# Final sums of a hybrid attention and MoE step: the residual add moved to POOL, a partial sum moved to VectorE, the norm two tiles later

## The chip, the cores and the metric

The kernel runs on one core of one Trainium2 chip. The metric is device time in microseconds (us) of one execution. Before the change it is 1516.88 us, the median of three runs (1515.74, 1516.88 and 1521.16).

## The reference

The reference is one layer of a diffusion backbone for 128 context tokens and 1024 latent tokens of width 1024: a norm, gated linear attention beside windowed attention, an output projection with a gated residual, then a mixture of 64 experts with a gated residual, and a last norm. The change lies in the end alone:

```python
routed = jnp.einsum('tef,efd->td', h * gates[..., None].astype(h.dtype), wd)
shared = (jax.nn.silu(xt @ swg) * (xt @ swu)) @ swd
...
xl = xl + g2 * moe(modulate(rms_norm(xl, norm_ffn_g[l]), sh2, sc2), *moe_p)
...
y_sample = rms_norm(xl, final_norm_g)
```

The shared expert has been added to the residual earlier. What is left for the end is: sum the routed outputs of a token, multiply the sum by the gate `g2`, add it to the residual, and apply the last norm.

## The kernel before

The 1152 tokens are 9 tiles (`NT`) of 128 rows, 1024 columns each, everything in 32-bit floats. Function `experts` runs the routed experts block by block and adds every block's rows into four partial sums per token in device memory. Its last part, which the change touches, is the **final sums**, tile by tile:

- **SP** (`load`, L2243) brings the four partial sums of a tile into on-chip memory (SBUF), 512 KB each, into a ring of `NB` = 6 tiles that lies where the expert weights were; so the trace calls these buffers `w_exp`. Partial sums 0 and 2 of the first four tiles are loaded first, then 1 and 3 of those tiles, then the row of final norm weights (`fg`, in the trace `own_gu<-in_final_g`), then tiles 4 to 8, all four each (in the order 0, 2, 1, 3). A tile from 6 on waits until its place in the ring is free (L2263).
- **TensorE (PE)** adds partial sums by multiplying with an identity matrix and accumulating in PSUM. For the left 512 columns (`ps_low`) it adds all four; for the right 512 columns (`ps_high`) it adds partial sums 1 and 3. That is six matmuls of 128x512 a tile: two in `add_early` (L2388), and L2399 (high) and L2402 (low) twice each. For tiles from 3 on, `add_early(t)` waits for VectorE to be done with tile t-3.
- **VectorE (DVE)** adds partial sums 0 and 2 of the right half itself (`pair`, L2517, both inputs in SBUF). `total(t)` then adds this to `ps_high` (L2524), multiplies `ps_low` by the gate (L2526), multiplies the right half by the gate (L2528, both inputs in SBUF) and adds the result `r` to the residual `x1` (L2530, both inputs in SBUF). `norm(t)` takes a reciprocal of 128x1 (L2536) and scales the tile (L2538, a SCALAR_TENSOR_TENSOR with both tensors in SBUF). VectorE's queue is written out by hand: `pair(t)`, `total(t)`, `norm(t-1)`, and so on; the pairs of tiles 0 to 3 come ahead of all totals.
- **ScalarE (ACT)** squares and sums the tile after its residual add (L2468) and takes the root (L2470); `norm(t)` waits for it.
- **POOL** gathers and scatters rows for the experts and has nothing to do in the final sums.
- **SP** stores each tile when its norm is done (L2268), behind all loads in the same queue.

`r` and `fg` lie in the buffers named `own_gu`, the gate in `g_rows`, the residual in `x`. In an earlier stage of the kernel (output projection and routing) POOL already adds a product to the residual with the same instruction and shape (`add_shared`, L1892), while VectorE builds routing tables (L2023, L2025).

Of the kernel before, what the change touches and what calls it, by code (L numbers as in the profile page):

```python
# [8 lines left out]
ALU = mybir.AluOpType  # L9
# [4 lines left out]
D = 1024  # L14
KD = D // P
NT = 9
# [21 lines left out]
def cond_of(t):  # L38

    return 0 if t == 0 else 1  # L40
# [2074 lines left out]
def experts(nc, dram, keep):  # L2115
# [6 lines left out]
    with ExitStack() as ctx:  # L2122
# [6 lines left out]
        def sem(name):  # L2129
            return nc.alloc_semaphore(name)  # L2130
# [10 lines left out]
        s, h, hT = ([buf[:, SMALL_AT + (2 * k + i) * FF:SMALL_AT + (2 * k + i + 1) * FF] for i in range(2)] for k in range(3))  # L2141
# [7 lines left out]
        H = D // 2  # L2149
        NS = 4  # L2150
        NB = 3 * NW // NS
        FIRST = 4
        OPEN = 3
        sums = w[:].rearrange("p (t s) n -> p t s n", s=NS)
        r = [own_gu[0][:, i, :] for i in range(2)]
# [3 lines left out]
        ps_high = [ps_x[:, 0:H], ps_x[:, H:D], ps("ps_high7", [P, H])[:]]  # L2159
# [14 lines left out]
            sem("low7_done"), sem("high7_done"), sem("pair7_done"), sem("g7_done"), sem("x7_done"), sem("ssq7_done"),  # L2174
            sem("std7_done"), sem("rstd7_done"), sem("out7_done"))
        stored, all_down = sem("stored"), sem("all_down")

        def fours(eng, body):

# [8 lines left out]

        def first(i):
            return isinstance(i, int)  # L2190

        def expert_of(eng, b, half):

# [77 lines left out]
        @block.gpsimd  # L2271
        def _(pool):
            def gather(k, b):
                pool.tensor_copy(gi[k][:], keep["tab"][:, b, 0:1]).then_inc(gi_done, 1)  # L2274
                pool.wait_ge(gi_done, b + 1 - X_EARLY)
                pool.sem_inc(passed, 1)
                pool.indirect_dma_start(out=x[k], out_offset=None, in_=dram["h2"],
                                        in_offset=bass.IndirectOffsetOnAxis(ap=gi[k][:], axis=0),
                                        bounds_check=T - 1, oob_is_err=False).then_inc(x_in[k], 16)

            for k in range(X_EARLY, 4):
                pool.memset(x[k], 0.0).then_inc(x_clear, 1)
                pool.wait_ge(x_clear, k + 1 - X_EARLY)
                gather(k, k)

            def body(i):
                for k in range(4):
                    b = i * 4 + k

                    pool.wait_ge(xT_done, b + 1)  # L2290
                    pool.wait_ge(gate_kept, b + 1)
                    pool.sem_inc(passed, 1)
                    gather(k, b + 4)
                    if not first(i):

                        pool.wait_ge(y_out[k], i * 16)
                        pool.sem_inc(passed, 1)
                    if not (first(i) and k < 2):

                        pool.wait_ge(y_out[(k + 2) % 4], (i + k // 2) * 16)  # L2300
                        pool.sem_inc(passed, 1)
                    pool.tensor_copy(si[k][:], keep["tab"][:, b, 1:2]).then_inc(si_done, 1)
                    pool.wait_ge(si_done, b + 1)
                    pool.wait_ge(y_act, b + 1)
                    pool.wait_ge(y_dve, b + 1)
                    pool.sem_inc(passed, 1)
                    pool.indirect_dma_start(out=dram["y"][k % 2], out_offset=bass.IndirectOffsetOnAxis(ap=si[k][:], axis=0),  # L2307
                                            in_=y[k], in_offset=None,
                                            bounds_check=2 * SUM_ROWS - 1, compute_op=ALU.add).then_inc(y_out[k], 16)

            last, before = fours(pool, body)
            for k in range(4):
                pool.wait_ge(x_in[k], before + (16 if k < X_EARLY else 32))

        @block.tensor
        def _(pe):
# [75 lines left out]
            for t in range(NT):  # L2392
                if t >= OPEN:

                    pe.wait_ge(g_done, 2 * (t - 2))
                    add_early(t)
                for i in (1, 3):
                    pe.wait_ge(sum_in[t % NB][i], 16 * (t // NB + 1))
                    up = pe.matmul(ps_high[t % 3], keep["ident"][:], sums[:, t % NB, i, H:D], start=(i == 1), stop=(i == 3))  # L2399
                    if i == 3:  # L2400
                        up.then_inc(high_done, 1)
                    low = pe.matmul(ps_low[t % 3], keep["ident"][:], sums[:, t % NB, i, 0:H], start=False, stop=(i == 3))  # L2402
                low.then_inc(low_done, 1)
# [23 lines left out]
        @block.scalar  # L2427
        def _(act):
            nc.scalar.preload_act_table_set("silu_and_others")

            def copy(out, in_):
                return act.activation(out, in_, ACT.Copy)  # L2432

            move_x(act, copy, xT_act, 0, 0, 0, False)

            def own_down(b, wait):

                e = expert_of(act, b, 1)
                act.wait_ge(w_ready, e + 1)
                if wait:  # L2440
                    act.wait_ge(down_done, b)
                copy(own_d[:], w[:, (e % NW) * 3 + 2, :]).then_inc(own_d_done, 1)

            def body(i):
                for k in range(4):
                    b, par = i * 4 + k, k % 2
                    act.wait_ge(gu_done, b + 1)
                    if not (first(i) and k < 2):

                        act.wait_ge(h_done, b - 1)  # L2450
                    act.activation(s[par], ps_g[par][:, 0:FF], ACT.Silu).then_inc(silu_done, 1)  # L2451
                    move_x(act, copy, xT_act, 0, 1 - par, b + 1, not (first(i) and k == 0))
                    if not (first(i) and k == 0):
                        move_y(act, copy, y_act, 0, (k + 3) % 4, b - 1, stores_before(i, k))
                    act.wait_ge(hT_done, b + 1)
                    if not (first(i) and k < 2):
                        act.wait_ge(down_done, b - 1)
                    copy(hT[par], ps_h[:, 0:P]).then_inc(hT_kept, 1)
                    own_down(b, not (first(i) and k == 0))

            last, before = fours(act, body)
            move_y(act, copy, y_act, 0, 3, last, before)
            nc.scalar.preload_act_table_set("sqrt_and_others")
            for t in range(NT):
                act.wait_ge(x_done, t + 1)
                if t >= 1:
                    act.wait_ge(ssq_done, t)
                act.activation(junk, keep["x1"][:, t, :], ACT.Square, accum_out=ssq[:, t:t + 1]).then_inc(ssq_done, 1)  # L2468
                act.wait_ge(ssq_done, t + 1)
                act.activation(std[:, t:t + 1], ssq[:, t:t + 1], ACT.Sqrt, scale=1.0 / D, bias=keep["eps"][:]).then_inc(std_done, 1)  # L2470

        @block.vector
        def _(dve):
# [45 lines left out]
            def total(t):  # L2519
                s = sums[:, t % NB, :, H:D]  # L2520
                g2 = keep["g2"][:, cond_of(t), :]
                dve.wait_ge(high_done, t + 1)
                dve.wait_ge(pair_done, t + 1)
                dve.tensor_tensor(r[t % 2][:, H:D], ps_high[t % 3], s[:, 2, :], ALU.add).then_inc(g_done, 1)  # L2524
                dve.wait_ge(low_done, t + 1)
                dve.tensor_tensor(r[t % 2][:, 0:H], ps_low[t % 3], g2[:, 0:H], ALU.mult)  # L2526
                dve.wait_ge(g_done, 2 * t + 1)
                dve.tensor_tensor(r[t % 2][:, H:D], r[t % 2][:, H:D], g2[:, H:D], ALU.mult).then_inc(g_done, 1)  # L2528
                dve.wait_ge(g_done, 2 * t + 2)
                dve.tensor_tensor(keep["x1"][:, t, :], keep["x1"][:, t, :], r[t % 2], ALU.add).then_inc(x_done, 1)  # L2530

            def norm(t):
                dve.wait_ge(std_done, t + 1)
                if t == 0:
                    dve.wait_ge(fg_in, 16)
                dve.reciprocal(rstd[:, t:t + 1], std[:, t:t + 1]).then_inc(rstd_done, 1)  # L2536
                dve.wait_ge(rstd_done, t + 1)
                dve.scalar_tensor_tensor(out=keep["x1"][:, t, :], in0=keep["x1"][:, t, :], scalar=rstd[:, t:t + 1], in1=fg,  # L2538
                                         op0=ALU.mult, op1=ALU.mult).then_inc(out_done, 1)
# [3 lines left out]
            for t in range(NT):  # L2543
                if t >= FIRST:
                    pair(t)
                total(t)
                if t >= 1:
                    norm(t - 1)
            norm(NT - 1)


# [145 lines left out]
```

## Time and profile before

| | us |
|---|---|
| median of three runs | 1516.88 |
| lowest, highest run | 1515.74, 1521.16 |
| profiled execution, its own time | 1514.84 |
| its span in the trace | 1512.8 |
| busy over the span: PE, VectorE, ScalarE, POOL | 1444.6, 734.1, 530.9, 529.7 |
| first load of the final sums issued | 1442.29 |
| first total on VectorE | 1462.65 |
| last norm begins | 1507.55 |

The span is what the trace covers; the execution's own time is 2.0 us longer. Times in the rows count from the span's start. PE is busy for 95% of the whole span, but that is a mean over many stages; the final sums are the last 70 us. A row of the timeline has the start, the duration, the engine, the line, the operation, what it writes and reads, the shapes and a count; what stands in brackets is idle time of the engine just before it, and what ended that. Consecutive instructions of VectorE overlap by some 0.08 us in these rows: the next one begins a little before the last one's recorded end.

### The profile page before, as it was taken

The numbers are of one execution on the slowest core, as the hardware profiler recorded it, in microseconds if no ns is written. First come the engines' busy times: TensorE is split into PE (matmuls) and PEld (weight loads), VectorE is DVE, ScalarE is ACT, GpSimd is POOL, SyncE is SP. The second block draws the span as 40 slices with busy tenths as digits, with TensorE's granted clock in tenths as the row PEclk, the third lists the DMA queues.
The fourth block names the chain that finished last, engine by engine and source line by source line (L and its number), as shares of the span: only waits on it lengthen the run. The fifth ranks groups of instructions, "written<-read, shape, count | busy, mean of one in ns | idle before, by whom it ended". The sixth has DMA issues, their size and how long they took to land. (4 is left out here: it accounts for less than half of the span.)

```text
span 1512.8 us, 29310 instructions
## 1 busy us (share of the span) xinstructions
PE 1444.6 (95%) x9083; PEld 860.0 (57%) x9084; DVE 734.1 (49%) x1624; ACT 530.9 (35%) x1258; POOL 529.7 (35%) x587
## 2 busy tenths in 40 slices
PE   7999999999799989999998999999999999999876
PEld 3564688888646644555454555555555555555422
DVE  2400054552577742667864444443444444444438
ACT  3410166443166741121101434343333343433312
POOL 0001135355154211111113455554555555555500
PEclk9999999999899989999999999999999999999979
DMA  9991002100194037003005999999999999996498
GB/s 342 393 361 53 21 5 54 50 15 19 59 362 146 2 75 313 28 28 126 8 1 211 315 340 316 340 334 344 347 327 336 334 323 325 270 246 138 72 327 339
DMA packets 114116, 304.29 MB, mean 201 GB/s; under 512 B 14365, under 2 KB 33649, under 8 KB 113277
## 3 DMA queue, kind: packets, MB, share of 16 engines
q1 hardware_dynamic: 88126, 217.11, 38.4%
q0 software_dynamic: 25920, 86.27, 23.2%
q8 instruction: 42, 0.69, 0.2%
q14 instruction: 28, 0.22, 0.0%
HBM read 233.27 MB, written 81.20 MB: 208 GB/s over the span
## 5 line engine op out<-in xcount | busy, mean ns | idle before, releaser
L2360 PE MATMUL ps_g<-w_exp,mix 128*64 x1408 | 325.9, 385 | 4.4 <-DVE mix L2411 3.3
L2363 PE MATMUL ps_g<-own_gu,mix 128*64 128x256 f32 x1408 | 326.0, 385 | 0.0
L2307 POOL DMA_INDIRECT sum_rows<-mix,scatter_row x88 | 190.9, 2169 | 218.1 <-DVE mix L2419 198.6
L2360 PEld LDWEIGHTS ps_g<-w_exp,mix 128*64 128x64 f32 x1408 | 187.1, 138 | 105.9 <-issue 8.7
L2363 PEld LDWEIGHTS ps_g<-own_gu,mix 128*64 128x64 f32 x1408 | 187.0, 138 | 0.0
L2332 PE MATMUL ps_y<-w_exp,mix 128*64 x352 | 171.6, 610 | 2.3 <-ACT own_d L2432 2.3
L2333 PE MATMUL ps_y<-own_d,mix 128*64 128x512 f32 x352 | 171.6, 610 | 0.0
L650 PE MATMUL ps_f<-late,hT 128*128 128x256 f32 x624 | 140.9, 382 | 0.0
L2480 DVE COPY own_gu<-w_exp 128x2048 f32 x89 | 109.3, 1228 | 63.0 <-issue 43.7
L650 PEld LDWEIGHTS ps_f<-late,hT 128*128 128x128 f32 x624 | 117.2, 191 | 17.2 <-issue 1.5
L2432 ACT ACTIVATE own_d<-w_exp 128x1024 f32 x88 | 93.2, 1059 | 36.6 <-issue 34.5
L2502 DVE SCALAR_TENSOR_TENSOR mix<-mix,ps_g 128x128 f32<-128x128 f32 x88 | 30.6, 347 | 145.8 <-ACT mix L2451 145.8
L2432 ACT ACTIVATE mix<-ps_y 128x512 f32<-128x512 f32 x88 | 52.5, 597 | 119.0 <-PE ps_y L2333 117.7
L2419 DVE COPY mix<-ps_y 128x512 f32<-128x512 f32 x88 | 60.9, 692 | 58.3 <-PE ps_y L2333 56.9
L2432 ACT ACTIVATE mix<-ps_x 128x512 f32<-128x512 f32 x89 | 53.1, 597 | 69.8 <-PE ps_x L2324 69.0
L2451 ACT ACTIVATE mix<-ps_g 128x128 f32<-128x128 f32 x88 | 24.4, 277 | 151.6 <-PE ps_g L2363 147.6
L2332 PEld LDWEIGHTS ps_y<-w_exp,mix 128*64 128x64 f32 x352 | 41.2, 137 | 63.9 <-issue 53.4
L2411 DVE COPY mix<-ps_x 128x512 f32<-128x512 f32 x89 | 61.5, 691 | 32.3 <-PE ps_x L2324 32.3
L1881 POOL TENSOR_TENSOR h<-h,w_exp 128x1024 f32<-128x1024 f32 x9 | 21.1, 2344 | 142.3 <-DVE h L1933 111.7
L897 POOL TENSOR_TENSOR pr<-qkT,fac 128x192 f32<-128x192 f32 x48 | 34.5, 749 | 99.0 <-PE ps_a L691 79.9
L1690 PE MATMUL ps_o<-w_exp,mix 128*128 128x512 f32 x144 | 65.3, 607 | 3.6 <-DMA w_exp<-in_w_out 2.8
L2274 POOL COPY gather_row<-tab 128x1 int32 (+1 forms) x90 | 65.2, 724 | 0.2
(366 smaller groups left out, 2526.9 us busy)
## 6 DMA issues: line engine op xcount, KB each, us to landing
w_exp<-in_exp_w_gate SPq DMA_DIRECT2D x64, 512.0 KB, 3.8
w_exp<-in_exp_w_up SPq DMA_DIRECT2D x64, 512.0 KB, 4.7
w_exp<-in_exp_w_down SPq DMA_DIRECT2D x64, 512.0 KB, 5.6
sum_rows<-mix SPq DMA_DIRECT2D x10, 2048.0 KB, 18.5
w_exp<-sum_rows SPq DMA_DIRECT2D x36, 512.0 KB, 14.7
ada_ring<-in_w_ada SPq DMA_DIRECT2D x8, 2048.0 KB, 12.1
wring<-in_w_ada SPq DMA_DIRECT2D x6, 1024.0 KB
h_rows<-h SPq DMA_DIRECT2D x9, 512.0 KB, 2.6
```

Of the source, the lines that this page charges most:

```text
L650: last = pe.matmul(fill_bank(k), hT[:, j, t * P:(t + 1) * P], keep["late_half"](half)[:, j, :], start=(j == 0), stop=(j == KD - 1))
L1690: last = pe.matmul(ps_o[:, n, :], rows_of, wo[:, j, n * 512:(n + 1) * 512], start=(j == 4), stop=(j == 3))
L2274: pool.tensor_copy(gi[k][:], keep["tab"][:, b, 0:1]).then_inc(gi_done, 1)
L2307: pool.indirect_dma_start(out=dram["y"][k % 2], out_offset=bass.IndirectOffsetOnAxis(ap=si[k][:], axis=0), in_=y[k], in_offset=None, bound ...
L2332: pe.matmul(ps_y[0:HALF, cols], hT[par][:, 0:HALF], w[:, slot * 3 + 2, cols], start=True, stop=True)
L2333: last = pe.matmul(ps_y[HALF:P, cols], hT[par][:, HALF:P], own_d[:, cols], start=True, stop=True)
L2360: pe.matmul(ps_g[par][0:HALF, 0:2 * FF].rearrange("p (k f) -> p k f", k=2), xT[par][:, j * P:j * P + HALF], w[:, bass.ds(slot * 3, 2), ff] ...
L2363: last = pe.matmul(ps_g[par][HALF:P, 0:2 * FF].rearrange("p (k f) -> p k f", k=2), xT[par][:, j * P + HALF:(j + 1) * P], own_gu[par][:, :, ...
L2411: copy(xT[par][:, half * 512:(half + 1) * 512], ps_x[:, half * 512:(half + 1) * 512]).then_inc(done, 1)
L2419: copy(y[k][:, half * 512:(half + 1) * 512], ps_y[:, half * 512:(half + 1) * 512]).then_inc(done, 1)
L2432: return act.activation(out, in_, ACT.Copy)
L2480: dve.tensor_copy(own_gu[par][:], w[:, bass.ds((e % NW) * 3, 2), :]).then_inc(own_gu_done, 1)
```

## The change

Four edits, all in `experts`:

1. POOL adds the residual of tiles 0 to 7, after the last scatter, each when VectorE's second multiply of the tile is done. For tile 8 VectorE still does it.
2. For odd tiles VectorE adds partial sum 1 of the right half (both inputs in SBUF) in place of a matmul of PE.
3. `norm` runs two tiles behind `total` rather than one.
4. `total(t)` waits, from tile 2 on, for POOL's add of tile t-2, since the two `r` buffers alternate; ScalarE waits for POOL's add, and for tile 8 for VectorE's.

```diff
+        def by_dve(t):
+
+            return t % 2 == 1
...
+            for t in range(NT - 1):
+
+                pool.wait_ge(g_done, 2 * t + 2)
+                pool.tensor_tensor(keep["x1"][:, t, :], keep["x1"][:, t, :], r[t % 2], ALU.add).then_inc(x_done, 1)
...
-                    up = pe.matmul(ps_high[t % 3], keep["ident"][:], sums[:, t % NB, i, H:D], start=(i == 1), stop=(i == 3))
+                    if i == 3 or not by_dve(t):
+                        up = pe.matmul(ps_high[t % 3], keep["ident"][:], sums[:, t % NB, i, H:D], start=(i == 1 or by_dve(t)), stop=(i == 3))
...
-                act.wait_ge(x_done, t + 1)
+                if t < NT - 1:
+                    act.wait_ge(x_done, t + 1)
+                else:
+                    act.wait_ge(x_last, 1)
...
+                if by_dve(t):
+                    dve.wait_ge(sum_in[t % NB][1], 16 * (t // NB + 1))
+                    dve.wait_ge(pair_done, t + 1)
+                    dve.tensor_tensor(s[:, 2, :], s[:, 2, :], s[:, 1, :], ALU.add).then_inc(third_done, 1)
+                    dve.wait_ge(third_done, t // 2 + 1)
                 dve.wait_ge(high_done, t + 1)
                 dve.wait_ge(pair_done, t + 1)
+                if t >= 2:
+
+                    dve.wait_ge(x_done, t - 1)
...
-                dve.wait_ge(g_done, 2 * t + 2)
-                dve.tensor_tensor(keep["x1"][:, t, :], keep["x1"][:, t, :], r[t % 2], ALU.add).then_inc(x_done, 1)
+                if t == NT - 1:
+                    dve.wait_ge(g_done, 2 * t + 2)
+                    dve.tensor_tensor(keep["x1"][:, t, :], keep["x1"][:, t, :], r[t % 2], ALU.add).then_inc(x_last, 1)
...
-                if t >= 1:
-                    norm(t - 1)
+                if t >= 2:
+                    norm(t - 2)
+            norm(NT - 2)
             norm(NT - 1)
```

VectorE's order before, around tile 5 (L2517 pair, L2524 to L2530 total, L2536 and L2538 the norm of tile 4):

```order
L2517 TENSOR_TENSOR w_exp<-w_exp 128x512
L2524 TENSOR_TENSOR own_gu<-ps_high,w_exp 128x512
L2526 TENSOR_TENSOR own_gu<-ps_h,g_rows 128x512
L2528 TENSOR_TENSOR own_gu<-own_gu,g_rows 128x512
L2530 TENSOR_TENSOR x<-x,own_gu 128x1024
L2536 RECIPROCAL mix<-mix 128x1
L2538 SCALAR_TENSOR_TENSOR x<-x,mix,own_gu 128x1024
```

Here tile 5 costs seven instructions, the add of 1024 columns (L2530) among them.

VectorE's order now, around tile 5 (the lines of the changed file: L2530 pair, L2538 the third partial sum, L2545 to L2549 total, L2558 and L2560 the norm of tile 3):

```order
L2530 TENSOR_TENSOR w_exp<-w_exp 128x512
L2538 TENSOR_TENSOR w_exp<-w_exp 128x512
L2545 TENSOR_TENSOR own_gu<-ps_high,w_exp 128x512
L2547 TENSOR_TENSOR own_gu<-ps_h,g_rows 128x512
L2549 TENSOR_TENSOR own_gu<-own_gu,g_rows 128x512
L2558 RECIPROCAL mix<-mix 128x1
L2560 SCALAR_TENSOR_TENSOR x<-x,mix,own_gu 128x1024
```

The 1024-wide add has left the tile, a 512-wide add has come in on odd tiles, and the norm is that of one tile earlier.

POOL's queue now, behind its last scatter (L2312):

```order
L2312 DMA sum_rows<-mix,scatter_row 2560x1024
L2185 UNCONDITIONAL_BRANCH
L2184 REGISTER_ALU
L2184 COMPARE_AND_BRANCH
L2187 TENSOR_LOAD mix
L2187 ISA x2
L2188 TENSOR_LOAD mix
L2188 ISA x2
L2318 REGISTER_ALU x2
L2322 TENSOR_TENSOR x<-x,own_gu 128x1024 x8
```

The eight adds are new; before, the queue ended with the row ahead of them.

VectorE's end of the program now, from the second multiply of tile 8 on:

```order
L2549 TENSOR_TENSOR own_gu<-own_gu,g_rows 128x512
L2552 TENSOR_TENSOR x<-x,own_gu 128x1024
L2558 RECIPROCAL mix<-mix 128x1
L2560 SCALAR_TENSOR_TENSOR x<-x,mix,own_gu 128x1024
L2558 RECIPROCAL mix<-mix 128x1
L2560 SCALAR_TENSOR_TENSOR x<-x,mix,own_gu 128x1024
L2558 RECIPROCAL mix<-mix 128x1
L2560 SCALAR_TENSOR_TENSOR x<-x,mix,own_gu 128x1024
```

Three norms (tiles 6, 7 and 8) now stand behind the last add, where two stood before.

## Rows read from the trace of the kernel before

**Rows 1.** Chain that ended last, from 1440 us: start us, us, what.
```profile
1458.20 12.30 DMA own_gu<-in_final_g
...
1505.85 1.16 ACT own_gu L2468 x2
```
**Rows 2.** Timeline of VectorE, tile 4, up to the pair of tile 5.
```profile
1480.89 0.68 DVE L2517 TENSOR_TENSOR w_exp<-w_exp 128x512 f32<-128x512 f32 x1
1481.68 0.69 DVE L2524 TENSOR_TENSOR own_gu<-ps_x,w_exp 128x512 f32<-128x512 f32 x1
1482.29 0.68 DVE L2526 TENSOR_TENSOR own_gu<-ps_g,g_rows 128x512 f32<-128x512 f32 x1
1482.89 0.68 DVE L2528 TENSOR_TENSOR own_gu<-own_gu,g_rows 128x512 f32<-128x512 f32 x1
1483.61 1.22 DVE L2530 TENSOR_TENSOR x<-x,own_gu 128x1024 f32<-128x1024 f32 x1
1484.75 0.16 DVE L2536 RECIPROCAL mix<-mix 128x1 f32<-128x1 f32 x1
1484.94 1.28 DVE L2538 SCALAR_TENSOR_TENSOR x<-x,mix,own_gu 128x1024 f32<-128x1024 f32 x1
1486.14 0.69 DVE L2517 TENSOR_TENSOR w_exp<-w_exp 128x512 f32<-128x512 f32 x1
```
**Rows 3.** SP's last load, its time to landing, and DMA traffic from 1459 to 1496 us.
```profile
1481.63 1.07 SPq L2243 DMA_DIRECT2D w_exp<-sum_rows  x1
...
w_exp<-sum_rows SPq DMA_DIRECT2D x1, 512.0 KB, 14.9
...
DMA packets 4154, 15.15 MB, mean 410 GB/s; under 512 B 460, under 2 KB 460, under 8 KB 4151
```
**Rows 4.** Timeline of POOL, the stage of projection and routing: its residual adds.
```profile
744.93 3.09 POOL L1892 TENSOR_TENSOR x<-x,w_exp 128x1024 f32<-128x1024 f32 x1 [30.25 <-DVE w_exp L1992]
...
790.65 2.34 POOL L1892 TENSOR_TENSOR x<-x,w_exp 128x1024 f32<-128x1024 f32 x1 [9.34 <-DVE w_exp L1992]
```
**Rows 5.** Timeline of VectorE beside the first of these adds, and later, beside none.
```profile
743.64 1.22 DVE L1992 TENSOR_TENSOR w_exp<-ps_o,g_rows 128x1024 f32<-128x1024 f32 x1
744.77 1.05 DVE L2023 TENSOR_TENSOR w_exp<-iota,w_exp 128x864 bf16<-128x864 f32 x1
745.74 3.37 DVE L2025 TENSOR_TENSOR w_exp<-iota,w_exp 128x1024 bf16<-128x1024 f32 x1
...
787.45 1.22 DVE L2025 TENSOR_TENSOR w_exp<-iota,w_exp 128x1024 bf16<-128x1024 f32 x1
```
**Rows 6.** Timeline of VectorE: the total of tile 0, the second multiply of tile 3.
```profile
1462.65 0.69 DVE L2524 TENSOR_TENSOR own_gu<-ps_x,w_exp 128x512 f32<-128x512 f32 x1 [3.43 <-PE ps_x L2399]
...
1464.12 0.68 DVE L2528 TENSOR_TENSOR own_gu<-own_gu,g_rows 128x512 f32<-128x512 f32 x1
...
1477.64 0.68 DVE L2528 TENSOR_TENSOR own_gu<-own_gu,g_rows 128x512 f32<-128x512 f32 x1
```
**Rows 7.** Timeline of PE: two matmuls of tile 1, the last one of tile 8.
```profile
1463.31 1.02 PE L2399 MATMUL ps_x<-w_exp,ident 128*128 128x512 f32 x2
1464.17 1.02 PE L2402 MATMUL ps_g<-w_exp,ident 128*128 128x512 f32 x2
...
1500.22 1.02 PE L2402 MATMUL ps_h<-w_exp,ident 128*128 128x512 f32 x2
```
**Rows 8.** Timeline of VectorE, the end.
```profile
1503.87 0.68 DVE L2528 TENSOR_TENSOR own_gu<-own_gu,g_rows 128x512 f32<-128x512 f32 x1
...
1507.35 0.16 DVE L2536 RECIPROCAL mix<-mix 128x1 f32<-128x1 f32 x1 [0.15 <-ACT mix L2470]
1507.55 1.28 DVE L2538 SCALAR_TENSOR_TENSOR x<-x,mix,own_gu 128x1024 f32<-128x1024 f32 x1
```
**Rows 9.** Stretches of different granted clock: us, busy time (count) by engine, PEclk, DMA share, GB/s.
```profile
1454.14:1457.56 3.42, 2.92 (x4) 1.12 (x4) 0.69 (x1) 0.00 (x0) 0.00 (x0) 0.50 1.03 422
1457.56:1505.35 47.79, 41.96 (x98) 18.16 (x96) 40.84 (x56) 11.55 (x24) 0.00 (x0) 1.00 0.99 396
```

More of the change, by code:

```diff
@@ L2176, in experts @@
         stored, all_down = sem("stored"), sem("all_down")
+        x_last, third_done = sem("x7_last"), sem("third7_done")
         def fours(eng, body):
```

## The prediction

> **What bounds the kernel now.** Read the chain of waits first, because the share of busy time is a mean over stages: PE's 95% says nothing about the last 70 us. From the arrival of the final norm's weights (1458.20 + 12.30 = 1470.50 us) the chain runs through VectorE's lines, tile after tile, and leaves it only for the last square and root on ScalarE [rows 1]. So the final sums end when VectorE ends. The timeline shows its loop without a gap: pair to pair takes 1486.14 - 1480.89 = 5.25 us [rows 2], for five tiles in a row.
>
> Two others are close behind. PE needs 0.86 us a matmul (1464.17 - 1463.31) and six a tile, 5.15 us; its last one ends at 1501.24 [rows 7], 2 us before VectorE's last total would need it. And SP's loads run at 410 GB/s without a break: four of 512 KB, 2.10 MB, a tile is 5.11 us, and the last load is issued at 1481.63 and lands 14.9 us later, at 1496.5 [rows 3]. So however fast VectorE becomes, it can win little here.
>
> **What the change does to VectorE alone.** Call E(t) the end of tile t's second multiply. Without the residual add the reciprocal follows the multiply by 0.60 (as other lines do in the row) instead of 1484.75 - 1482.89 = 1.86: -1.26 us a tile [rows 2]. The third partial sum on odd tiles costs what the pair costs from its start to the next line, 1481.68 - 1480.89 = 0.79 us [rows 2]. PE loses a matmul of 0.86 us on odd tiles, four in all, which nothing waits for as long as VectorE is behind. By these terms alone an even tile is 3.99 us and an odd one 4.78, and VectorE would wait for loads.
>
> **What POOL's add does to VectorE.** POOL's add of this shape takes 2.34 us when alone, 3.09 us at 744.93 [rows 4]. Beside the latter VectorE ran two operations that read two tensors from SBUF. The first, begun at 744.77, ended at 745.82, and POOL's add ended at 748.02, 2.20 us after it. The second, asked for at 745.74, took 3.37 us instead of 1.22 and ended at 749.11, 1.09 us after POOL's [rows 5]. So each waited for the other to finish, and won back 0.13 us of its start-up at a hand-over. Nothing of the two ran side by side. In the final sums the pair, the third partial sum, the second multiply and the norm's scaling all read two tensors from SBUF; the other two lines of a total read one from PSUM, and for those I take no waiting, as they come when POOL is done.
>
> What orders the two? POOL's add begins 0.07 us after the VectorE line it waits for (743.64 + 1.22 to 744.93) [rows 4, 5]. The norm's scaling comes 0.19 us after its reciprocal [rows 2], which is 0.11 us after E. POOL is ahead by 0.04 us, so I take it to go first: it ends at E + 0.07 + 2.34 = E + 2.41, and the scaling at E + 2.41 + 1.28 - 0.13 = E + 3.56, where without POOL it would end at E + 1.39. That is +2.17 us a tile. If the scaling goes first, POOL's add follows and the pair behind it waits the same 2.2 us: VectorE's queue is in order and its next line needs two SBUF inputs in either case, so the sum hardly depends on this.
>
> An even tile is thus 5.25 - 1.26 + 2.17 = **6.16 us**, an odd one **6.95 us**, against 5.25 before. The cover of POOL's add is 1.3 us of PSUM lines in a tile, but these stand behind the blocked line and can't be reached.
>
> **The start.** VectorE gains first. E(0) is 1464.12 + 0.68 = 1464.80 as before, since PE sets it [rows 6]. The third partial sum of tile 1 follows at once to 1465.40; POOL's add of tile 0, held by it, ends at 1465.40 + 2.34 - 0.13 = 1467.61. The multiply of tile 1, ready at 1466.71, waits for it: E(1) = 1467.61 + 0.55 = 1468.16. POOL then adds tile 1 from 1468.23 to 1470.57. Tile 2's high sum ends on PE at 1468.63 and its low one at 1469.5 (four and five matmuls of 0.86 after 1464.17, plus 1.02) [rows 7], so its multiply is ready at 1470.1, waits again, and E(2) = 1471.12. The norm's weights are there at 1470.50 [rows 1], and the norm of tile 0 now stands behind tile 2, so VectorE no longer waits for them. With POOL's third add the scaling ends at 1474.68, and tile 3 (third sum 0.79, then 0.61 and 0.60 to the multiply's start, and 0.68) gives E(3) = 1477.28. Before it was 1477.64 + 0.68 = 1478.32 [rows 6]: 1.04 us ahead.
>
> **The sum.** Tiles 4 to 8 are three even and two odd: 3 x 6.16 + 2 x 6.95 = 32.38, so E(8) = 1509.66, against 1503.87 + 0.68 = 1504.55 [rows 8]: 5.11 us late. Behind E(8) come the last add (to E + 1.26) and three norms at 1.39 us each, less overlap, ending at E + 5.43; before, two norms ended at 1507.55 + 1.28 = 1508.83, which is E + 4.28 [rows 8]. ScalarE's square and root of tile 8 take 1.5 us behind its add (1505.85 to 1507.35) [rows 1, 8] and are hidden by the norms of tiles 6 and 7. So +1.15 us more: **+6.3 us** in all. The last store is behind the last norm as before, and stores are 1.4 us apart, more than the 1.28 us that 512 KB need. SP's loads of tiles 6 to 8 wait for E(0) to E(2), none later than before. Against the profiled execution's 1514.84 that is 1521.1; that execution lies 2.0 us under the median, so I put it on the median: 1516.88 + 6.3 = **1523.2 us**, 0.41% slower. A measurement of this kernel can tell about 0.5%, 7.6 us, from no change; so this is within it, though with a sign.
>
> **A rule beside the rows.** The Trainium skill, "SBUF — State Buffer", section "Who interferes with whom", says that a VectorE instruction with two SBUF inputs contends with a GpSimd one that reads SBUF, and that the one that comes first holds the shared ports for its whole length while the other fully blocks. In kind the trace agrees (3.37 against 1.22 us). Taken literally nothing would be won back at a hand-over, and the sum would be that of the first rival; the 0.13 us of the rows decides for me.
>
> **Rivals.**
> - *Full hand-overs.* Nine waits would each cost 0.13 us more (one on POOL's first add, two on the multiplies of tiles 1 and 2, six on norms of tiles 0 to 5): +1.2, so +7.5 us, 1524.4. For it: POOL's spans are rough. Against: both ends in the rows show 0.13 or 0.14. Chance 0.10.
> - *No blocking here* (other side). If these operations ran beside POOL's add, VectorE would need 4 to 4.8 us a tile and wait for loads. The last lands at 1496.5; the two matmuls before it, fed 1.28 us earlier, and its own two put tile 8's low sum at about 1498.9, E(8) at 1500.2, the last norm at 1505.6: 3.2 us earlier than 1508.83, or 1513.7. Against it stands the 3.37 us, on the same kind of operands; for it, that the rows show other lines than these. Chance 0.10.
> - *PE's clock falls* (slower). The granted clock was 0.50 in stretches where PE had idled for loads, 1.00 from 1457.56 on, with PE busy 41.96 of 47.79 us [rows 9]. With fewer matmuls PE idles some 0.4 us here and there while it waits for loads. At half clock a matmul is 1.72 us, the 28 of tiles 4 to 8 last 48 us from 1473.6 to 1522, and VectorE's last total, due at 1507.8, would begin 13 us later: +19 us, 1536. It decides only from about 18 us of matmuls at half clock on, since PE is otherwise done by 1499. Chance 0.03.
>
> **How the numbers follow.** The forecast has the remaining 0.77. Its own size is uncertain by about 1.5 us (the hand-over, 0.13 or nothing, and the order in the first three tiles), and the three runs before differ by more, so I give 0.17 of it to times past +7.6 us. With half of the first rival and the third, slower by over 0.5% has 0.25. Faster by over 0.5% would need 7.6 us where even free overlap gives 3.2: 0.01. The rest, 0.74, is within 0.5%. The range is 1519 to 1527: the forecast and full hand-overs with 3 to 4 us for the spread of runs; it leaves out the other two rivals.
>
> **What would show it.** Right: POOL's eight adds at 2.34 us, the first near 2.9; VectorE's scaling at 3.4 us for the norms of tiles 0 to 5 and 1.28 for the last three (or, if it goes first, POOL at 3.6 and the pair near 2.9); multiplies of tiles 1 and 2 stretched; tiles 6.2 and 7.0 us apart; PE done near 1499 and idle. Wrong: scaling at 1.28 us and POOL at 2.34 us side by side, or tiles 5.1 us apart.

## The result, and the profile after

The changed kernel takes **1523.45 us** (median of 6 runs, 1523.19 to 1528.21), against 1516.72 us for the kernel before over the same period (6 runs, 1515.74 to 1521.16). The ratio is 1.0044, 95% interval 1.0031 to 1.0057: slower by 6.7 us or 0.44%. That is less than the half per cent that the prediction took for the least that can be told from no change, but the interval leaves no change out. The forecast was 1523.2 us.

The profiled execution of the changed kernel took 1526.46 us (span 1524.7), 3.0 us over its median, while that of before lay 1.9 us under this median. So their spans differ by 11.9 us and not by 6.7, and the difference has to be split by place before anything is read from it. E(t) is the end of tile t's second multiply, as in the prediction:

```
us                                      before    after   difference  predicted
last copy of y starts (combine done)   1442.10  1445.98     +3.9       (same code)
from there to E(0)                       22.70    24.45     +1.75       0
loop, E(0) to E(8)                       39.75    44.29     +4.54      +5.11
tail, E(8) to the end of the last norm    4.29     5.44     +1.15      +1.15
last norm's end to the end of the span    3.99     4.51     +0.52       0
```

The first two rows are code that the change doesn't touch; the last three, +6.2 us, are what it costs against this execution of the kernel before (why the start of that execution matters is said under e3_third_only). On VectorE an even tile (tile 4, from the end of tile 3) and an odd one (tile 5) now read so, in the timeline (start us, us, engine, line, operation, tile, shapes):

```profile
1482.93 3.39 DVE L2560 SCALAR_TENSOR_TENSOR x<-x,mix,own_gu 128x1024 f32<-128x1024 f32 x1
1486.25 0.68 DVE L2530 TENSOR_TENSOR w_exp<-w_exp 128x512 f32<-128x512 f32 x1
1487.02 0.69 DVE L2545 TENSOR_TENSOR own_gu<-ps_x,w_exp 128x512 f32<-128x512 f32 x1
1487.63 0.68 DVE L2547 TENSOR_TENSOR own_gu<-ps_g,g_rows 128x512 f32<-128x512 f32 x1
1488.22 0.68 DVE L2549 TENSOR_TENSOR own_gu<-own_gu,g_rows 128x512 f32<-128x512 f32 x1
1488.82 0.16 DVE L2558 RECIPROCAL mix<-mix 128x1 f32<-128x1 f32 x1
1489.02 3.40 DVE L2560 SCALAR_TENSOR_TENSOR x<-x,mix,own_gu 128x1024 f32<-128x1024 f32 x1
1492.33 0.68 DVE L2530 TENSOR_TENSOR w_exp<-w_exp 128x512 f32<-128x512 f32 x1
1493.12 0.69 DVE L2538 TENSOR_TENSOR w_exp<-w_exp 128x512 f32<-128x512 f32 x1
1493.84 0.69 DVE L2545 TENSOR_TENSOR own_gu<-ps_high,w_exp 128x512 f32<-128x512 f32 x1
...
1495.84 3.40 DVE L2560 SCALAR_TENSOR_TENSOR x<-x,mix,own_gu 128x1024 f32<-128x1024 f32 x1
```

Set against [rows 2], the residual add of 1.22 us is gone, and the norm's scaling has grown from 1.28 to 3.40 us. From scaling to scaling it is 6.09 us (even: 1489.02 - 1482.93) and 6.82 us (odd: 1495.84 - 1489.02), where the row before had 5.25. No row has idle time in front of it: the engine counts as busy while it waits. A wait of this kind is seen here only as a longer instruction.

POOL's adds in the timeline (the last column is POOL's idle time before, and what ended it):

```profile
1470.61 2.65 POOL L2322 TENSOR_TENSOR x<-x,own_gu 128x1024 f32<-128x1024 f32 x1 [21.36 <-DVE own_gu L2549]
1473.89 2.36 POOL L2322 TENSOR_TENSOR x<-x,own_gu 128x1024 f32<-128x1024 f32 x1 [0.63 <-DVE own_gu L2549]
...
1488.98 2.35 POOL L2322 TENSOR_TENSOR x<-x,own_gu 128x1024 f32<-128x1024 f32 x1 [3.74 <-DVE own_gu L2549]
```

The add of tile 4 begins at 1488.98, 0.04 us ahead of the scaling at 1489.02, and ends at 1491.33; the scaling ends at 1492.42, 1.09 us later. That is the pattern of [rows 5], where the blocked operation ended 1.09 us after POOL's. From tile 1 on the add runs at its lone speed (2.34 to 2.36 us), and VectorE does the waiting.

In the first tiles the multiplies pay: those of tiles 1 and 2 take 1.48 and 1.03 us instead of 0.68, as POOL's adds of tiles 0 and 1 end only at 1473.26 and 1476.25 (VectorE's timeline, tile 0's last two lines of the total, tile 1's third partial sum and the two multiplies):

```profile
1469.15 0.69 DVE L2547 TENSOR_TENSOR own_gu<-ps_g,g_rows 128x512 f32<-128x512 f32 x1 [0.27 <-PE ps_g L2412]
1469.75 0.68 DVE L2549 TENSOR_TENSOR own_gu<-own_gu,g_rows 128x512 f32<-128x512 f32 x1
1470.35 0.69 DVE L2538 TENSOR_TENSOR w_exp<-w_exp 128x512 f32<-128x512 f32 x1
...
1472.33 1.48 DVE L2549 TENSOR_TENSOR own_gu<-own_gu,g_rows 128x512 f32<-128x512 f32 x1
...
1475.76 1.03 DVE L2549 TENSOR_TENSOR own_gu<-own_gu,g_rows 128x512 f32<-128x512 f32 x1
```

And the end, which answers to [rows 8]: one add and three norms where there had been one add and two.

```profile
1514.04 0.68 DVE L2549 TENSOR_TENSOR own_gu<-own_gu,g_rows 128x512 f32<-128x512 f32 x1
1514.76 1.23 DVE L2552 TENSOR_TENSOR x<-x,own_gu 128x1024 f32<-128x1024 f32 x1
...
1516.09 1.28 DVE L2560 SCALAR_TENSOR_TENSOR x<-x,mix,own_gu 128x1024 f32<-128x1024 f32 x1
...
1517.48 1.28 DVE L2560 SCALAR_TENSOR_TENSOR x<-x,mix,own_gu 128x1024 f32<-128x1024 f32 x1
...
1518.88 1.28 DVE L2560 SCALAR_TENSOR_TENSOR x<-x,mix,own_gu 128x1024 f32<-128x1024 f32 x1
```

With POOL done, the scaling is 1.28 us again in the same program: the operation has not become dearer, it waits.

The +1.75 us ahead of E(0) has another cause. From the last copy of y to PE's first late matmul of tile 0 (the first of the sums of partial sums 1 and 3) both executions take the same, 17.68 us before (1459.78 - 1442.10) and 17.73 after (1463.71 - 1445.98); from there to E(0) it is 5.02 and 6.72 us. PE's timeline, before and after:

```profile
1459.78 1.12 PE L2399 MATMUL ps_x<-w_exp,ident 128*128 128x512 f32 x2 [1.72 <-DMA w_exp<-sum_rows]
```

```profile
1463.71 1.12 PE L2409 MATMUL ps_x<-w_exp,ident 128*128 128x512 f32 x2 [2.72 <-DMA w_exp<-sum_rows]
```

Stretches of different granted clock, after (us from the span's start; length, busy time and count of PE, its weight loads, VectorE, ScalarE, POOL; PE's clock as a share of full speed, DMA share, GB/s):

```profile
1458.00:1464.82 6.82, 3.36 (x7) 1.23 (x8) 1.38 (x2) 0.00 (x0) 0.00 (x0) 1.00 1.02 417
1464.82:1468.23 3.41, 3.41 (x6) 1.35 (x5) 0.05 (x1) 0.00 (x0) 0.00 (x0) 0.50 1.04 413
```

The granted clock was 0.50 (1.2 of 2.4 GHz) for 3.41 us just while PE made tile 0's late sums. In the trace of before such a stretch of 3.42 us came earlier, at 1454.14 [rows 9], and hid behind the loads. Ahead of both, PE had been busy about half of the time, with gaps while it waited for loads (3.36 of 6.82 us here, 1.63 of 3.41 us in before). Among all the profiled executions of this study, two had the late sums of tile 0 at full clock, before and e4_no_third, and they had the shortest starts, 22.70 and 22.56 us; in the other executions a half-clock stretch lay on them. The kernel e3_third_only has the start of before unchanged, and in its execution the start took 23.96 us. So the start varies by over 1 us with no change in the code, and single spans are better compared from E(0) on than as a whole.

### The profile page after: what moved, and what is told of

Its sections match the earlier page's. It is cut to its first block and busy times, and to the rows that moved or that the text cites. A ratio compares the mean times of both kernels' runs of the same rounds, so it can differ in the third digit from the quotient of the medians.

```text
span 1524.7 us, 29304 instructions
## 1 busy us (share of the span) xinstructions
PE 1442.8 (95%) x9075; PEld 859.0 (56%) x9076; DVE 741.0 (49%) x1620; ACT 531.3 (35%) x1258; POOL 547.6 (36%) x595
## 5 line engine op out<-in xcount | busy, mean ns | idle before, releaser
L2312 POOL DMA_INDIRECT sum_rows<-mix,scatter_row x88 | 188.3, 2139 | 220.4 <-DVE mix L2429 200.7
L210 POOL TENSOR_TENSOR mix<-mix,normg 128x512 f32<-128x512 f32 x9 | 11.4, 1268 | 153.3 <-ACT mix L365 153.3
```

## The experiments

The theory: POOL's add and a VectorE operation with two SBUF inputs run one after the other, so each tile gets most of the add's 2.34 us back in the scaling. The rivals: the later norm and its waits for POOL cost the time; the third partial sum does. "Loop" is E(0) to E(8), "tail" E(8) to the end of the last norm. Kernels e1 to e5_psum_first were run once each, beside one run of before on the same chip (1519.06 us, for e3_third_only a median of 1518.17), so their loops are read, not their times. The edits are shown shortened.

**e1_no_add.** POOL's add touches one column of each tile only; the residual of the other columns is left out for tiles 0 to 7.

```
-pool.tensor_tensor(x1[:, t, :],   x1[:, t, :],   r[t % 2],          ALU.add)
+pool.tensor_tensor(x1[:, t, 0:1], x1[:, t, 0:1], r[t % 2][:, 0:1],  ALU.add)
```

> The changed kernel with POOL adding one column of each tile instead of 1024 (the residual of the other columns of tiles 0 to 7 is left out). Call M the time from the end of tile 0's second multiply to the end of tile 8's: 39.75 us before, 44.29 us after the change. Theory (POOL's add and VectorE's two-input operations run one at a time): with the add gone the norm's scaling is 1.28 us everywhere, tiles come as fast as the loads (about 5.1 us), M about 35.5, the whole some 9 us below the changed kernel. Rival (the new order, the new waits or the third partial sum cost the time themselves): scaling still above 3 us or tiles still 6 us apart, M about 44.

Loop 34.34 us, tail 5.44, one run 1513.75 us. VectorE and POOL in the timeline:

```profile
1487.94 1.28 DVE L2560 SCALAR_TENSOR_TENSOR x<-x,mix,own_gu 128x1024 f32<-128x1024 f32 x1
1489.15 0.68 DVE L2530 TENSOR_TENSOR w_exp<-w_exp 128x512 f32<-128x512 f32 x1
1490.42 0.69 DVE L2545 TENSOR_TENSOR own_gu<-ps_x,w_exp 128x512 f32<-128x512 f32 x1 [0.59 <-PE ps_x L2409]
```

```profile
1487.92 0.19 POOL L2322 TENSOR_TENSOR x<-x,own_gu 128x1 f32<-128x1 f32 x1 [4.52 <-DVE own_gu L2549]
```

All the handshakes are still there, and the scaling is 1.28 us. So in the loop the waits and the later norm cost nothing; the add's length does, 9.95 us of loop. (The later norm has its cost in the tail, which stays at 5.44 us.) A miss is what bounds the loop then: I had put it at the loads, 5.11 us a tile, and the rows show VectorE waiting for PE, with the tiles behind tile 4 4.71 to 4.73 us apart, the mean of PE's 5.15 and 4.29 (six and five matmuls of 0.86).

**e2_fg_psum.** The norm's weights are spread by PE into PSUM, so that the scaling reads one input from SBUF and one from PSUM. A row of 4 KB is loaded for this; the 512 KB load stays.

```
-dve.scalar_tensor_tensor(out=x1[:, t, :], in0=x1[:, t, :], scalar=rstd, in1=fg, ...)
+dve.scalar_tensor_tensor(out=x1[:, t, :], in0=x1[:, t, :], scalar=rstd, in1=ps_y[:], ...)
+for n in range(2): pe.matmul(ps_y[:, cols(n)], ones, fg_row[:, cols(n)])
```

> The changed kernel with the final norm's weights in PSUM (spread there by two matmuls of one row), so that the norm's scaling reads one tensor from SBUF instead of two; queue orders are as they were. Theory (a VectorE operation blocks against POOL's add only by its second SBUF input): scaling 1.28 us beside an unstretched POOL add of 2.34 us; the pair or third sum behind it waits for the rest, about 0.9 to 1.1 us longer than 0.68; tiles about 4.9 and 5.7 us apart, M about 37. Rival (POOL's add slows whatever VectorE runs beside it, or both are held by writing SBUF): scaling stays above 3 us or POOL's add grows to above 3 us, M 43 or more.

Loop 37.54 us, steps 4.95 and 5.70. VectorE, and POOL's add beside it:

```profile
1488.55 1.28 DVE L2573 SCALAR_TENSOR_TENSOR x<-x,mix,ps_y 128x1024 f32<-128x1024 f32 x1
1489.75 1.68 DVE L2542 TENSOR_TENSOR w_exp<-w_exp 128x512 f32<-128x512 f32 x1
1491.53 0.69 DVE L2550 TENSOR_TENSOR w_exp<-w_exp 128x512 f32<-128x512 f32 x1
```

```profile
1488.52 2.36 POOL L2325 TENSOR_TENSOR x<-x,own_gu 128x1024 f32<-128x1024 f32 x1 [2.60 <-DVE own_gu L2561]
```

This is the sharpest test: the same operation of the same size, begun 0.03 us after POOL's add, takes 1.28 us beside it instead of 3.40. The pair behind it, with two SBUF inputs, then waits for POOL's end (1490.88) and ends 0.55 us later. What counts is where the operands lie, not POOL's work as such, nor DMA traffic; nor is it the writing, since the scaling writes SBUF in both kernels.

**e3_third_only.** The kernel before, with the third partial sum on VectorE and everything else left.

```
+if t % 2 == 1: dve.tensor_tensor(s[:, 2, :], s[:, 2, :], s[:, 1, :], ALU.add)
-pe.matmul(ps_high, ident, sums[t][1])        # odd tiles
```

> The kernel before with the third partial sum of odd tiles moved from PE to VectorE, and nothing else: VectorE adds all residuals, the norm runs one tile behind. Theory (VectorE sets the end, PE does not): tiles 3, 5 and 7 become 0.75 to 0.8 us longer, M about 42 against 39.75, the end 2.3 us later than before, PE's end some 3 us earlier and unused. Rival (PE's six matmuls of 5.15 us held VectorE back): M stays at 39.75 or falls.

Loop 41.08 us, +1.33 where 2.3 were expected, one run 1523.52. An odd tile cost +0.72 us (5.97 against 5.25), about as expected; tile 3 cost the same 0.72 and tile 1 0.35. But from E(1) to E(2) it took 4.45 us where before took 5.64. The norm of tile 0 stands in this stretch, and in before it waits 1.10 us for the norm's weights; here E(0) came 1.26 us later after the last copy of y, and the weights were there. The reciprocal of tile 0, before and here:

```profile
1470.60 0.16 DVE L2536 RECIPROCAL mix<-mix 128x1 f32<-128x1 f32 x1 [1.10 <-DMA own_gu<-in_final_g]
```

```profile
1477.13 0.15 DVE L2543 RECIPROCAL mix<-mix 128x1 f32<-128x1 f32 x1
```

So of the missing 1.0 us most is no gain of the third sum: the loop of 39.75 us has a wait of 1.2 us in it that came of an early E(0). With a start like that of e3_third_only the loop of before would be some 38.6 us (39.75 - 5.64 + 4.45, an estimate), and against that the third sum costs 2.5 us. By itself it costs VectorE time that it hasn't got.

**e4_no_third.** The changed kernel with PE's matmul put back on odd tiles.

```
-return t % 2 == 1
+return False
```

> The changed kernel without the third partial sum on VectorE: PE keeps its six matmuls on every tile. Theory: the blocking is untouched, every tile is 6.1 us, M about 42 (three odd tiles in the blocked stretch at 0.74 us each less), the whole about 2 us below the changed kernel. Rival (PE or the loads are what tiles wait for): tiles stay or become longer, since PE has more work.

Loop 42.59 us, every tile from 4 on 6.08 or 6.09 us, scaling 3.39 to 3.40. Of the changed kernel's +4.54 us of loop, 1.70 (44.29 - 42.59) are the third sum's. The other 2.84 are 0.84 a tile (6.09 against 5.25) on tiles 4 to 8, where the wait for POOL's add costs more than the move saved, less 1.4 us on tiles 1 to 3, where one norm fewer stands and the wait for the norm's weights is gone.

**e5_psum_first, e5_timed.** The changed kernel in another order: the two lines that read PSUM, for the next tile, stand right behind the multiply that starts POOL, and the norm of the tile before comes behind them.

```
 multiply(t)              # POOL's add of tile t starts here
+from_psum(t + 1)         # the two lines that read PSUM
-norm(t - 2)
+norm(t - 1)
```

> The changed kernel in another order on VectorE: behind the second multiply of a tile come the two PSUM lines of the next tile, then the norm, and the next tile's pair and third sum stand ahead of the multiply. Nothing is added or removed. Theory: the two PSUM lines (0.61 and 0.60 us) now run beside POOL's add, so the scaling waits about 1.0 us instead of 2.1, tiles about 4.9 and 5.7 us apart, M about 37, and one norm fewer stands behind the last add (last norm 4.3 us after tile 8's multiply instead of 5.4): 8 us below the changed kernel. Rival (POOL's add slows PSUM lines as well): the PSUM lines grow above 1 us and M stays above 43.

Loop 37.09 us, tail 4.29, one run 1516.12. VectorE, and POOL's add:

```profile
1491.12 0.68 DVE L2549 TENSOR_TENSOR own_gu<-ps_x,w_exp 128x512 f32<-128x512 f32 x1
1491.72 0.67 DVE L2551 TENSOR_TENSOR own_gu<-ps_g,g_rows 128x512 f32<-128x512 f32 x1
1492.32 0.14 DVE L2565 RECIPROCAL mix<-mix 128x1 f32<-128x1 f32 x1
1492.50 2.21 DVE L2567 SCALAR_TENSOR_TENSOR x<-x,mix,own_gu 128x1024 f32<-128x1024 f32 x1
```

```profile
1491.27 2.35 POOL L2322 TENSOR_TENSOR x<-x,own_gu 128x1024 f32<-128x1024 f32 x1 [2.36 <-DVE own_gu L2556]
```

The PSUM lines run at 0.68 us beside the add, and the scaling waits only for the 1.1 us that is left of it. The prediction said that this cover stands behind the blocked line "and can't be reached"; another order reaches it. Timed as a kernel of its own:

> The kernel of e5_psum_first, the order alone: timed. Theory: the loop is 37.1 us against 39.75 before, with the same tail of 4.3 us, so the time is 1.5 to 3 us under before, ratio 0.998 to 0.999; against the changed kernel, 8 to 9 us less. Rival (its look of 3 us under before was chance): no difference from before.

1518.18 us (12 runs) against 1518.3 (29 runs), ratio 0.9992, interval 0.9980 to 1.0005. The loop was 37.10 us, as in e5_psum_first, and so 2.65 us under that of before, but the runs show no difference that can be measured. What of it is lost is taken up below.

**e6_both.** e2_fg_psum and e5_psum_first together; the 512 KB load of the weights is dropped, since one row is enough.

> The changed kernel with both remedies: the norm's weights in PSUM and the two PSUM lines of the next tile behind the multiply, so that 2.7 us of lines with one SBUF input stand behind each of POOL's adds of 2.34 us; the 512 KB load of the weights is gone (a row of 4 KB is loaded instead). Theory: no VectorE line waits for POOL any more and VectorE's own 4.0 and 4.8 us a tile are below PE's mean of 4.72 and the loads; M about 34.5 to 35.5, last norm 4.3 us after the last multiply, the time about 1512.5, 4 us below before and 11 below the changed kernel. Rival (POOL's add costs VectorE time in some other way too): M above 37 and no gain on before.

Loop 35.12 us as expected, tail 4.29; time 1516.74 us against 1518.17, ratio 0.9989 (0.9978 to 0.9999), 1.7 us instead of 4. PE's timeline at the start, and the clock there:

```profile
1460.64 3.54 PE L2409 MATMUL ps_y<-own_d,mix 1*128 1x512 f32 x4 [1.12 <-DMA own_d<-in_final_g]
1464.11 2.08 PE L2419 MATMUL ps_x<-w_exp,ident 128*128 128x512 f32 x2
```

```profile
1460.86:1467.68 6.82, 6.82 (x8) 2.22 (x8) 0.69 (x1) 0.00 (x0) 0.00 (x0) 0.50 1.03 412
```

PE waits for the row, spreads it at half clock for 3.54 us, and makes tile 0's late sums only then: the start takes 27.31 us. What the loop gained was largely lost ahead of E(0), by the added matmuls and the clock.

**e7_both_no_third.** e6_both with PE's matmul put back on odd tiles.

> The run with both remedies, and PE keeping all six matmuls (no third partial sum on VectorE). Theory: now PE is the bound, at 5.15 us a tile, M about 38, 3 us above the run with the third sum, whereas in the changed kernel taking it out saved 1.7 us of M. Rival (loads at 5.11 us a tile bind in both): M within 1 us of the run with the third sum.

Loop 39.16 us, 5.15 us a tile, PE's six matmuls; 1519.49 us, ratio 1.0012 (0.9998 to 1.0026). Here the third sum on VectorE is worth 4.0 us of loop, where in the changed kernel it cost 1.7: its sign hangs on which engine bounds the loop.

**e8_row_first, e9_spread_later.** Two ways to get e6_both's start back: the row is loaded first and spread while PE waits for the first sums, or the spreading matmuls stand behind tile 0's late ones.

```
 e8:  +sp.dma_start(fg_row, final_g)     # ahead of the first load of sums
      +spread()                          # ahead of add_early(0)
 e9:  +if t == 1: spread()               # behind tile 0's late matmuls
```

> The kernel of e6_both, with the one row of norm weights loaded ahead of the partial sums' loads and spread by PE ahead of its early matmuls. Theory (blocking sets the loop, and e6_both lost its gain because the row came late and PE spread it at half clock just ahead of tile 0's late matmuls): the loop, from the second multiply of tile 0 to that of tile 8, stays near 35 us; from the last copy of y to E(0) it takes 22.7 to 24.5 us again in place of 27.3; so the time is 1512.5 to 1514.5 us, ratio to before about 0.9965. Rival (the loop ends with loads and PE, and an earlier start is only paid back in the loop): loop 37 to 39 us, time as e6_both, 1516 to 1518.

> The kernel of e6_both with PE's two spreading matmuls moved behind tile 0's late matmuls; the row's load stays behind the first six loads. Theory: from the last copy of y to E(0) 22.7 to 24.5 us in place of 27.3, since nothing stands ahead of tile 0's late matmuls; tile 1's late sums come 1.7 to 3.5 us later, of which POOL's first add hides some 2, so the loop is 35 to 36.5 us; time 1513 to 1515.5, a little behind e8_row_first. Rival (start only paid back in the loop): loop 38 us, time as e6_both, 1516 to 1518.

e8_row_first: loop 35.12, start 24.99, tail 4.28; **1515.24 us** (12 runs) against 1518.3 (29 runs), ratio 0.9981 (0.9969 to 0.9993), faster by 2.9 us. The loop was as expected; the start was 0.5 us longer than the range given, the time 0.7 us above its range, and the gain 2.9 instead of 5 us, of which the start explains only a part. The rival, a start that is paid back in the loop, is out for this kernel: its loop is that of e6_both, with a start 2.3 us shorter. e9_spread_later: start 25.09, but loop 37.22 instead of 35 to 36.5, as tile 1's late sums stood behind the spreading (the steps to E(1) and E(2) are 1.2 and 0.9 us longer than in e8_row_first, the others as there); 1518.18 us, ratio 0.9995 (0.9983 to 1.0007), a miss. e8_row_first has the lowest ratio here, though its interval overlaps that of e6_both: with it PE's spreading stands ahead of the early sums, and PE still waits 2.71 us for the loads of tile 0's late ones, as its timeline shows.

```profile
1444.30 3.75 PE L2407 MATMUL ps_y<-own_d,mix 1*128 1x512 f32 x4 [1.91 <-DMA own_d<-in_final_g]
...
1460.10 1.17 PE L2419 MATMUL ps_x<-w_exp,ident 128*128 128x512 f32 x2 [2.71 <-DMA w_exp<-sum_rows]
```

**Do loops and times agree?** From E(0) to the end of the span before took 48.03 us. The kernels that were timed, with the start from the last copy of y, set against e3_third_only's 23.96 (the start of before with half clock on it, as all of these had). The column "sum, loop 38.6" takes 38.6 us instead of 39.75 for the loop of before:

```
                   E(0) to end   start     sum    sum, loop 38.6    measured (ratio x 1518)
after                 +6.21      +0.49     +6.7        +7.9                 +6.7
e5_timed              -2.16      +0.78     -1.4        -0.2                 -1.2
e6_both               -4.15      +3.35     -0.8        +0.4                 -1.7
e7_both_no_third      -0.11      +0.93     +0.8        +2.0                 +1.8
e8_row_first          -4.14      +1.03     -3.1        -1.9                 -2.9
e9_spread_later       -2.04      +1.13     -0.9        +0.3                 -0.8
```

Each measured value is uncertain by 1.6 to 2.1 us. The column "sum" agrees with them within 1 us, but it takes the late start from one execution and the loop with the wait for the weights from another, and no trace has both: the profiled execution of before takes 70.73 us from the last copy to the end, and the estimate with a late start comes to 70.8 as well. On either footing the sums are those of the column beside it. They lie 0.2 to 2.1 us above the measured values, all on one side, and e6_both's by more than its uncertainty. So loops and times agree to about 2 us, not to 1 us. Where the common 1 us comes from is open; the profiled executions need not be the usual ones (that of the changed kernel took 3.0 us more than its median). The 2.65 us that e5_timed's loop is shorter shrink to 1.5 on this footing, and 0.8 us of a longer start stand against them.

In the kernels with the new order the start is longer for a reason of their own too: the third sum of tile 1, 0.6 us, stands there ahead of the multiply of tile 0 (not in e7_both_no_third, which has none).

## Why the prediction was right

- **POOL's add blocks the scaling: right.** 3.39 to 3.40 us for the norms of tiles 0 to 5, 1.28 for the last three; 3.4 was predicted. e1_no_add and e2_fg_psum show the cause: without the add's length, or with one operand in PSUM, it is 1.28.
- **The hand-over: right in kind, a little small.** The blocked operation ends behind the first one's end by less than its own length. For an add or multiply it is 0.13 us less, as taken from [rows 5] (the multiply of tile 1 ends 0.55 us after POOL, and takes 0.68 alone). For the scaling it is 1.28 - 1.09 = 0.19. With 0.13 a tile was 6.16, and 6.08 was measured. The rival of full hand-overs is out, and with it the page's rule taken literally (the Trainium skill, "SBUF — State Buffer", "Who interferes with whom"): the other instruction does wait for the end of the first, but then ends 0.13 to 0.19 us sooner than its whole length would have it.
- **Odd tiles: 6.83 us, predicted 6.95.** The third sum takes 0.74 us up to the next line ((1493.84 - 1492.33) - (1487.02 - 1486.25)), not the 0.79 of the pair.
- **Who goes first: right.** POOL began 0.03 to 0.04 us ahead, as worked out.
- **The first tiles: right.** E(1) to E(3) came 3.38, 2.98 and 6.03 us apart, predicted 3.36, 2.96 and 6.16. POOL's first add took 2.65 us, not "near 2.9" (the prediction's own times, 1464.87 to 1467.61, give 2.74): it began 0.18 us after E(0) instead of 0.07, the third sum had already run 0.26 us when it began, and ended at 1471.04; the add ended 2.22 us later, the same hand-over.
- **The tail: right**, 5.44 us (predicted 5.43).
- **The sum: right by two errors that cancel.** The loop is 0.57 us shorter than predicted (hand-over and third sum), and behind the last norm the span goes on 0.52 us longer (4.51 against 3.99), which no step had. The last store lands 2.65 us after its issue before and 2.67 us after the change, so the difference lies behind the store: at the end of the program POOL's DRAIN instruction begins 0.37 us after the other engines' semaphore instructions instead of 0.03, and takes 0.31 us instead of 0.17. Every kernel derived from the changed one has about 4.5, before and e3_third_only 4.0; what of the change makes it was not tried.
- **The start: assumed unchanged, and it isn't constant.** The prediction's E(0) = 1464.80 rested on an execution in which the half-clock stretch fell where nothing waits. The difference in time hangs on that. In before, the 1.2 us of an early E(0) are lost again in the wait for the norm's weights (e3_third_only); in the changed kernel that norm stands behind tile 2, as the prediction saw, nothing waits for the weights, and a late E(0) is kept to the end. With the early start for both, the loop and what follows cost 6.2 us, near the forecast's 6.3; with a late one for both they cost some 7.4 (an estimate, 6.2 + 1.2). The runs, 6.7 us with 2 us of uncertainty, can't tell these apart, so that forecast and median lie 0.3 us from each other is luck in part. The rival "PE's clock falls" had only asked about matmuls from tile 4 on; where a fall happened was the start, at 1 to 2 us.
- **No blocking, the rival on the other side: out.** e1_no_add shows what it would have cost. The rival's price was 3.2 us less at the last norm's end. From the first load of sums (1443.78) to that end (1507.45), e1_no_add took 63.67 us, before 66.55 (1442.29 to 1508.84): 2.9 us less. But its reason was wrong. The loads run without a break [rows 3], and were taken as the limit at 5.11 us a tile; e1_no_add waited for PE, which works without a gap from the first late sum on. The loads were close behind: the last one landed at 1498.05, 0.75 us before PE came to it. And e1_no_add's start was 1.4 us longer than that of before, so that the two prices agree is luck in part.

## What to carry to other kernels

Before work is handed to another engine, look where the operands of both lie: two engines that each read two tensors from SBUF took turns here, and the work came back to the engine that it was taken from, 2.1 us for the 1.26 saved. The move loses nothing when the busy engine has lines that read PSUM to put beside it (e5_timed, level with before), and gained 1.7 to 2.9 us when one operand was moved to PSUM as well; but then PE's share and the place of the added matmuls decide (e7_both_no_third, e6_both, e8_row_first). And a step that costs in one version, such as the third sum, can be what the better version needs.

## What the runs showed of the hardware that was not expected

- The hand-over differs by operation: the scaling with its extra scalar ended 0.19 us sooner after POOL's add than its own length, an add or multiply 0.13.
- POOL's add of one column took 0.19 us and held nothing up, even when it began 0.02 us ahead of the scaling (which took 1.28 us). Only the first one, behind a third sum, took longer, 0.47 us.
- A stretch at half clock of 3.41 us, at a place that moves from execution to execution, lay on the first late sums in most profiles (in e6_both one of 6.82 us); it moved E(0) by 1 to 2 us, which the kernel before gets back behind E(1) and the changed one doesn't.
